# Expert 0's rows from an early gather and one-hot products; its weight splits in the output projection; experts chosen by a sorted eight

### Which function is being tuned?

```python
x = x + jnp.einsum('bsd,de->bse', mixed, w_out)          # output projection
h2 = rmsnorm(x, norm_ffn_g)
return x + hier_moe(h2, rgw, rgb, rew, reb, w1, w3, w2)
...
def hier_moe(h, gw, gb, ew, eb, w1, w3, w2):             # 1024 tokens, 32 experts
    g_logits = jnp.einsum('td,dg->tg', xt, gw) + gb      # 4 groups
    g_sel = jnp.argmax(g_logits, axis=-1)
    e_logits = (jnp.einsum('td,de->te', xt, ew) + eb).reshape(t, N_GROUPS, EXPERTS_PER_GROUP)
    e_in_group = jnp.take_along_axis(e_logits, g_sel[:, None, None], axis=1)[:, 0]
    top_v, top_i = lax.top_k(e_in_group, TOP_K_INNER)    # 2 experts of the chosen group
    ...
    def expert_block(args):
        xb, e = args
        return (jax.nn.silu(xb @ w1[e]) * (xb @ w3[e])) @ w2[e]
```

### Which lines change?

- `choose` takes the best group and the two best experts from VectorE's `max` and `max_index` (the eight largest, sorted) where a reduce, a compare with the falling index and another reduce were done three times.
- For tiles 0 to 5, expert 0's tokens are found inside the last tile's output projection (`early_slots`, `early_tokens`); GpSimd gathers these rows then, and slots that are not yet filled read a row of zeros that is added to `h2_rows`.
- TensorE turns the gathered rows by a product with the identity and adds the rows of tiles 6 and 7 by products of `h2` with a one-hot matrix (`first_rows`), all into the same two PSUM banks, which two products with zeros open.
- The last tile's `h2` is made by ScalarE (scale) and GpSimd (gain) where VectorE did it.
- Three of expert 0's four up blocks are split in tiles 3 to 6 of the output projection, into four new buffers `w0_hi` that share the memory of all four `wd` buffers. The down blocks of experts 0 and 1, of which three were loaded in the output projection, are loaded when expert 0's up products release that memory; expert 2's up loads stand between them.
- `tok_of` is made before the gates, and `blocks_of_experts` moves from the first expert to the last.

```diff
 def route
+        row = t * P + (t >= EARLY)
+        sp.dma_start(s.h2_rows[row:row + P, :], h2[t % 2][:, :]).then_inc(h2_stored[t % 2], 16)
         if t in (1, 3, 5):
             sp.wait_ge(out_ready, 2 * t + 2)
             s.load_a(sp, 0, 0, t // 2)
-            if t < 5:
-                s.load_b(sp, 0, 0, t // 2)
-            else:
-                s.load_b(sp, 1, 1, 0)
-        sp.wait_ge(s.xg_in[0], 16)
         for q in range(2, 4):
             s.load_a(sp, 1, 1, q)
-        s.load_b(sp, 1, 1, 1)
+        for q in range(4):
+            sp.wait_ge(s.a_used, q + 1)
+            if q < 2:
+                s.load_b(sp, 0, 0, q)
+            s.load_a(sp, 2, 0, q)
+        for q in range(2):
+            s.load_b(sp, 1, 1, q)
...
+        pool.wait_ge(out_ready, 2 * EARLY + 2)
+        pool.memset(blank[:, :].bitcast(F32), 0.0).then_inc(blank_set, 1)
+        pool.wait_ge(tok0_ready, 1)
...
+        pool.indirect_dma_start(xg0[:, :], None, s.h2_rows[0:ZERO_ROW + 1, :],
+                                bass.IndirectOffsetOnAxis(ap=tok0[:, 0:1].bitcast(U32), axis=0)
+                                ).then_inc(s.xg_in[0], 16)
+        pool.wait_ge(scaled, 1)
+        pool.tensor_tensor(last, last, gain[:, :], ALU.mult).then_inc(h2_ready, 1)
         pool.wait_ge(s.tok_ready, 1)
-        for j in range(2):
-            pool.indirect_dma_start(s.xg[j][:, :], None, s.h2_rows,
+        for k in range(2):
+            pool.wait_ge(h2_stored[k], 16 * NT // 2)
+        pool.indirect_dma_start(s.xg[1][:, :], None, s.h2_rows,
...
 choose (VectorE)
-            first(lgg, NG, col(0), col(1))
-            link(nc.vector.tensor_scalar(og[:, :], t2[:, 0:NG], col(1), -1e30, ALU.not_equal, ALU.mult))
+            link(nc.vector.max(top_g[:, :], lg[:, t, 0:8]))
+            link(nc.vector.max_index(at_g[:, :], top_g[:, :], lg[:, t, 0:8]))
+            link(nc.vector.tensor_scalar(og[:, :], iota_e[:, PAD:8], at_g[:, 0:1], -1e30, ALU.not_equal, ALU.mult))
...
-            first(e1[:, :], NE, col(3), col(1))
-            link(nc.vector.tensor_scalar(hot[:, 0, t, :], t2[:, :], col(1), None, ALU.is_equal))
-            link(nc.vector.scalar_tensor_tensor(out=e1[:, :], in0=hot[:, 0, t, :], scalar=-2e30, in1=e1[:, :],
-                                                op0=ALU.mult, op1=ALU.add))
-            first(e1[:, :], NE, col(4), col(1))
+            link(nc.vector.max(top_e[:, :], e1[:, :]))
+            link(nc.vector.max_index(at_e[:, :], top_e[:, :], e1[:, :]))
+            link(nc.vector.tensor_scalar(hot[:, 0, t, :], iota_e[:, :], at_e[:, 0:1], None, ALU.is_equal))
...
 tensor
+        def early_tokens():
+            for t in range(EARLY):
+                ins = nc.tensor.matmul(psum[0:CAP, 7, 384:385], oh_early[:, t, :], tok_z[:, t:t + 1],
+                                       start=(t == 0), stop=(t == EARLY - 1))
+            ins.then_inc(tok0_summed, 1)
+            for b in range(2):
+                nc.tensor.matmul(psum[:, b, 0:4 * CAP], hot_m[:, 0, 0:4, :].rearrange("p t e -> p (t e)"),
+                                 blank[:, :], start=True, stop=False)
+        def first_rows(rows, hots, stop=False):
+            for c in range(KC):
+                ins = nc.tensor.matmul(psum[:, c // 4, (c % 4) * CAP:(c % 4 + 1) * CAP],
+                                       rows[:, c * P:(c + 1) * P], hots, start=False, stop=(stop and c % 4 == 3))
+            return ins
...
+        positions(EARLY, EARLY + 1)
         logits(NT - 1, 1)
+        pe.wait_ge(s.xg_in[0], 16)
+        first_rows(xg0, s.ident[0:CAP, 0:CAP])
+        pe.wait_ge(oh_ready, 2)
+        first_rows(h2[EARLY % 2], oh_late[0][:, :])
+        pe.wait_ge(assigned, 1)
+        positions(EARLY + 1, NT)
+        pe.wait_ge(oh_ready, 3)
+        pe.wait_ge(h2_ready, NT)
+        first_rows(h2[(EARLY + 1) % 2], oh_late[1][:, :], stop=True).then_inc(s.x_turned, 1)
         pe.wait_ge(hot_ready, 1)
         tokens(0, EARLY)
-        pe.wait_ge(assigned, 1)
-        positions(EARLY, NT)
 def experts
 scalar (first expert)
-                act.wait_ge(s.tok_ready, 1)
-                for q in range(1, 3):
-                    high_a(0, 0, q)
-                nc.scalar.activation(table[:, :], s.totals[:, 0:1], ACT.Sigmoid)
                 x_high(0, 0, True)
                 high_a(0, 0, 3)
-                high_a(0, 1, 0, first=True)
+                high_a(0, 1, 0)
+                act.wait_ge(s.routed, 1)
+                nc.scalar.activation(table[:, :], s.totals[:, 0:1], ACT.Sigmoid)
                 x_high(0, 1, True)
 vector (first expert; x_low(0, 0) is now in route, after place)
-                dve.wait_ge(s.gather_out, 1)
-                low_a(0, 0, 0)
-                low_a(0, 0, 1)
-                x_low(0, 0)
-                low_a(0, 0, 2)
                 low_a(0, 0, 3)
                 low_a(0, 1, 0)
                 x_low(0, 1)
-                blocks_of_experts()
```

More of the change, by code:

```diff
@@ L12 @@
 from contextlib import ExitStack
+from functools import partial
 import concourse.bass as bass
@@ L46 @@
 N_OV = (2 * SEQ - NE) // CAP
+EARLY = 6
+ZERO_ROW = EARLY * P
 SLOTS = (NE + N_OV) * CAP
@@ L176, in build @@
         s.select, s.taken = select, taken
-        s.h2_rows = dram("h2_rows", [SEQ, DM])
+        s.h2_rows = dram("h2_rows", [SEQ + 1, DM])
         s.shifted = dram("shifted", [P, NH, 768])
@@ L192, in build @@
         attend(nc, a, s)
-        s.sem = late_sem = sem
+        s.sem = late_sem = s.spare = sem
         fresh = [sem(f"fresh{i}") for i in range(48)]
@@ L210, in build @@
         s.asg = sb("asg", [P, 8, 2, NT], 203.125)
-        s.late_ready, s.gather_out = sem("late_ready"), sem("gather_out")
+        s.late_ready, s.routed = sem("late_ready"), sem("routed")
         s.late = {n: sb("late_" + n, shape, at) for n, shape, at in (
@@ L222, in build @@
         s.xg = [sb(f"xg{i}", [CAP, DM], 64 + 4 * i) for i in range(2)]
-        s.a_high, s.a_low = sem("a_high"), sem("a_low")
+        s.a_high, s.a_low, s.a_used = sem("a_high"), sem("a_low"), sem("a_used")
+        s.w0_hi = [sb(f"w0_hi{q}", [P, 2048], 128 + 8 * q, F32R) for q in range(4)]
         s.xg_in = [sem(f"xg_in{i}") for i in range(2)]
@@ L1839, in route @@
     iota_e = sb("iota_e", [P, NE], 173)
-    iota_r = sb("iota_r", [P, NE], 173.125)
     iota_c = sb("iota_c", [P, CAP], 173.25)
@@ L1844, in route @@
     v = sb("r_v", [P, 24, NT], 175.25)
-    lg = sb("lg", [P, NT, NG + NE], 176)
-    e1, t1, t2 = (sb(f"r_{n}", [P, NE], 177.25 + 0.125 * k) for k, n in enumerate(["e1", "t1", "t2"]))
+    PAD = 8 - NG
+    lg = sb("lg", [P, NT, PAD + NG + NE], 176)
+    e1 = sb("r_e1", [P, NE], 177.25)
+    top_g, top_e = sb("r_top_g", [P, 8], 177.375), sb("r_top_e", [P, 8], 177.40625)
+    at_g, at_e = sb("r_at_g", [P, 8], 177.4375, U32), sb("r_at_e", [P, 8], 177.46875, U32)
     g_d, g_e = sb("g_d", [P, NT, NG], 177.625), sb("g_e", [P, NT, NG], 177.75)
@@ L1852, in route @@
     picked = sb("r_picked", [P, 2, NT, NE], 190)
+    tok_z, iota_1 = sb("tok_z", [P, NT], 174.0625), sb("iota_1", [P, CAP], 174.125)
+    oh_late = [sb(f"oh_late{i}", [P, CAP], 174.5 + 0.375 * i) for i in range(2)]
+    oh_early, near = sb("oh_early", [P, EARLY, CAP], 120), sb("near", [P, NT], 182.25)
+    zeros = sb("zero_row", [P, DM // P], 177.9375)
+    blank = sb("blank", [P, 4 * CAP], 122.25, F32R)
+    tok0, xg0 = sb("tok0", [CAP, 1], 203.625, I32), sb("xg_early", [CAP, DM], 152)
     rw_in, gain_in = sem("rw_in"), sem("gain_in")
@@ L1858, in route @@
     rw_scaled = sem("rw_scaled")
+    s.h2_stored = h2_stored
     logits_ready = sem("logits_ready")
@@ L1865, in route @@
     lg_taken = sem("lg_taken")
+    inversed, oh_ready, tok0_summed, tok0_ready = (s.spare(n) for n in ("inversed", "oh_ready", "tok0_summed", "tok0_ready"))
+    scaled = s.spare("row_scaled")
+    blank_set = s.spare("blank_set")
+    zero_set, zero_stored = s.spare("zero_set"), s.spare("zero_stored")
     def sync(sp):
@@ L1871, in sync @@
         sp.dma_start(gain_col[:, :], a["g_ffn_col"]).then_inc(rw_in, 16)
+        sp.wait_ge(zero_set, 1)
+        sp.dma_start(s.h2_rows[ZERO_ROW:ZERO_ROW + 1, :].rearrange("o (p n) -> (o p) n", p=P), zeros[:, :]
+                     ).then_inc(zero_stored, 16)
         for t in range(NT):
@@ L1882, in sync @@
                 s.load_a(sp, 0, 0, t // 2)
-                if t < 5:
-                    s.load_b(sp, 0, 0, t // 2)
-                else:
-                    s.load_b(sp, 1, 1, 0)
-        sp.wait_ge(s.xg_in[0], 16)
         for q in range(2, 4):
             s.load_a(sp, 1, 1, q)
-        s.load_b(sp, 1, 1, 1)
+        for q in range(4):
[5 more added lines that the diff above has]
+            s.load_b(sp, 1, 1, q)
     def gpsimd(pool):
         link = chained(pool, s.pool_chain)
+        pool.memset(zeros[:, :], 0.0).then_inc(zero_set, 1)
         pool.memset(eps[:, :], EPS).then_inc(const_ready, 1)
@@ L1902, in gpsimd @@
```

(169 more changed lines are left out.)

13 lines of the change are left out of this document (2 added, 11 removed).

### What did one profiled run look like?

The page is one execution under the profiler, slowest core; times in us unless marked ns, Lnnn a source line. Parts: engine busy times, 40 slices in busy tenths (PEclk is TensorE's granted clock), DMA queues, the critical chain, the costliest instruction groups (busy, mean ns, idle before and its releaser), DMA issues. The chain is left out here.

```text
span 1792.2 us, 24027 instructions
## 1 busy us (share of the span) xinstructions
PE 1689.0 (94%) x8726; PEld 1270.9 (71%) x8726; DVE 1448.2 (81%) x2069; ACT 942.9 (53%) x1217; POOL 151.6 (8%) x131
## 2 busy tenths in 40 slices
PE   7999999999999989999999999979999999999990
PEld 7768887777777767777777778757777777777760
DVE  6687869989789978766537976689989999999987
ACT  6543121133444445555565531168777877777762
POOL 1100000000000000000000000021212212121103
PEclk9999999999999999999999999989999999999995
DMA  5102132123353412312315843389999999999947
GB/s 211 66 12 82 60 106 71 59 65 88 106 190 122 150 48 70 142 54 65 124 36 182 323 151 147 140 300 387 396 399 398 406 399 407 393 403 393 403 190 285
DMA packets 76897, 359.83 MB, mean 201 GB/s; under 512 B 8876, under 2 KB 11468, under 8 KB 50444
## 3 DMA queue, kind: packets, MB, share of 16 engines
q1 hardware_dynamic: 67228, 325.14, 48.7%
q0 software_dynamic: 5888, 20.97, 3.6%
q10 hardware_dynamic: 3696, 12.59, 1.8%
HBM read 301.63 MB, written 55.98 MB: 200 GB/s over the span
## 5 line engine op out<-in xcount | busy, mean ns | idle before, releaser
L2597 DVE TENSOR_TENSOR wa_lo<-wa,w_hi 128x2048 fp32r<-128x2048 f32 x127 | 287.5, 2286 | 11.4 <-ACT w_hi L2488 10.0
L2488 ACT ACTIVATE w_hi<-wa 128x2048 fp32r<-128x2048 f32 x126 | 241.0, 1915 | 62.6 <-PE psum L2421 36.5
L1545 PE MATMUL psum<-h_hi,w_hi 128*128 128x512 f32 x512 | 211.3, 413 | 5.3 <-ACT gate_out L1230 2.7
L1545 PE MATMUL psum<-h_hi,w_lo 128*128 128x512 f32 x512 | 204.9, 400 | 0.0
L1545 PE MATMUL psum<-h_lo,w_hi 128*128 128x512 f32 x512 | 202.8, 396 | 0.0
L172 DVE MAX8 top<-sel 128x8 f32<-128x384 f32 (+5 forms) x192 | 171.3, 892 | 4.8
L170 DVE MATCH_REPLACE8 sel<-top,sel 128x384 f32<-128x384 f32 (+5 forms) x192 | 168.1, 876 | 0.0
L2389 PE MATMUL psum<-w_hi,xT_hi 128*96 128x512 f32 x508 | 162.6, 401 | 3.6 <-DVE xT_lo L2613 1.9
L2605 DVE TENSOR_TENSOR wb_lo<-wd,w_hi 128x2048 fp32r<-128x2048 f32 x62 | 139.3, 2288 | 32.1 <-ACT w_hi L2498 32.1
L2389 PE MATMUL psum<-wa_lo,xT_hi 128*96 128x512 f32 x512 | 160.1, 394 | 0.0
L2389 PE MATMUL psum<-w_hi,xT_lo 128*96 128x512 f32 x508 | 158.9, 394 | 0.0
(11 more groups left out here) (397 smaller groups left out, 3321.1 us busy)
## 6 DMA issues: line engine op xcount, KB each, us to landing
wa<-expert_up SPq DMA_DIRECT2D x128, 1024.0 KB, 10.5
wd<-expert_down SPq DMA_DIRECT2D x64, 1024.0 KB, 10.6
w<-w_gate SPq DMA_DIRECT2D x32, 512.0 KB, 4.2
gate_pre<-gate_out SPq DMA_DIRECT2D x64, 256.0 KB, 3.0
gate<-gate_pre SPq DMA_DIRECT2D x32, 512.0 KB, 6.0
ys<-yo ACTq DMA_DIRECT2D x31, 384.0 KB, 6.9
w<-w_T SPq DMA_DIRECT2D x18, 512.0 KB, 3.7
ys<-zeros SPq DMA_DIRECT2D x7, 1152.0 KB, 5.9
```

Source lines behind the costliest of these rows:

```text
L1545: ins = nc.tensor.matmul(psum[:, 7, :], w[:, k, :], x[:, k, half * 512:(half + 1) * 512], start=(n == 0), stop=(n == BURST - 1))
L2488: nc.scalar.activation(hi_a(j, q, first).rearrange("p c m n -> p (c m n)"), wa[j][q][:, :, :, :].rearrange("p c m n -> p (c m n)"), ACT.Co ...
L2597: nc.vector.tensor_tensor(wa_lo[j][q][:, :, :, :].rearrange("p c m n -> p (c m n)"), wa[j][q][:, :, :, :].rearrange("p c m n -> p (c m n)" ...
```

### How long did it take before?

| | |
|---|---|
| time, median of 3 runs | 1797.69 us (1796.96 to 1798.66) |
| span of the profiled execution | 1792.2 us |
| TensorE busy | 1689.0 us (94%) |
| VectorE busy | 1448.2 us (81%) |
| ScalarE busy | 942.9 us (53%) |
| chain that ended last: up products (L2389), down products (L2421) | 20%, 10% |
| last output projection product to first expert product | about 1156.7 to 1179.2 us of the span |

### What did the forecast say?

TensorE was taken to wait on a serial chain before expert 0, then be full to the experts' end. Starting expert 0 10 us earlier, less 1 us for expert 1's rows, gave 9 us: 1788.7 us, between 1785.5 and 1794.5.

### Faster or slower?

Run time stayed within half a per cent, up by 0.18%.

The changed kernel takes 1800.68 us (median) where the kernel before takes 1797.53 us: a ratio of 1.0018, 95% interval 1.001 to 1.0026. That is 3 us slower, where 9 us faster was forecast. The profiled execution of the changed kernel has a span of 1798.9 us.

What follows compares the result with a forecast made beforehand.

Steps and rivals of the forecast that it cites:

- weight splits moved into the output projection: In the output projection: splitting expert 0's weights there fills idle time; no cost was put in the sum.
- The start of expert 0, about 10 us earlier: After the last output projection product: expert 0's first product starts at about 1169 us instead of 1179.2, 10 us earlier.
- The gather for expert 0: Between the choice and expert 0's products: the gather, 6.36 us long, is taken off the serial chain.
- one group of eight row products at 2.5 us: Ahead of expert 0: eight products replace the transposes (1.55 us) and take an estimated 2.5 us.
- The choice of experts, 1.5 us less: On VectorE after the last tile's logits: about five small operations fewer, put at 1.5 us saved.
- The last row tile: Ahead of expert 0's row products: ScalarE and GpSimd make the last tile's rows meanwhile, in time; no cost.
- The early products on a full TensorE, 1 us: In the output projection: added products on a full TensorE delay the last tile by an estimated 1 us.
- The 1 us for expert 1's rows: In the experts: 1 us taken off the gain for a wait on expert 1's rows, whose gather has less lead.
- The full DMA engines as the way to the other side: Expert loop: late weight loads stall TensorE and return the whole gain, GpSimd's multiply adds, 1799 us; slower had chance 0.04.
- The later `blocks_of_experts`: At the last expert: the moved `blocks_of_experts` is hidden behind the last products, at no cost.

### Why was the prediction wrong?

**The main cause.** The change is slower because ScalarE, within the output projection, waits for a load. The split of expert 0's third weight block into its two parts was put at tile 5 of eight, and the load of that block is issued only when tile 5's normed rows have been sent to be stored (1133.13 us); the two blocks before it had been loaded a tile or more ahead of their splits. ScalarE stood 7.47 us at the split, and tile 5's copies out of PSUM came behind it in ScalarE's program. TensorE stood 4.55 us at the logits that read these copies, and then ran at half clock until about 1148. Between tile 5's transposes and the start of tile 7 the changed kernel needed 16.16 us, the kernel before 8.17 us. With this one split moved one tile later the kernel took 1792.6 us, ratio 0.9977 (0.9965 to 0.9988) to the kernel before; with the wait alone added to the kernel before, that one took 1807.1 us, ratio 1.0055 (1.0039 to 1.007).

**The step that failed.** The prediction said that the weight splits moved into the output projection fill idle time. ScalarE was indeed busy for only 6.3 of the 40 us from 1120 to 1160 us in the kernel before, but idle time of an engine is no place for work whose input is not there yet: the split is ahead of other work in that engine's program, and its wait is theirs. The sum took a price of zero for the move; it was 8.0 us. The load and store lines of the diff gave the order, and the trace of the kernel before had the times: this load issued at 1132.7 us and landed 6.0 us later, 4.5 us after tile 5's copies had started (1134.2 us).

**The start of expert 0, about 10 us earlier.** This term of the sum was mis-sized, by 6 us. The forecast put the last output projection product 1 us later, at about 1157.5 us, and expert 0 at 1169, so 11.5 us between them where the kernel before needed 22.69 us; the changed kernel needed 17.46 us. The stretch became 5.2 us shorter, not 11.2. The gather for expert 0 did leave the path, as forecast: TensorE does not wait for it. But the forecast followed VectorE's choice, put positions behind it and then one group of eight row products at 2.5 us, and left out what else TensorE has to do there. In the trace that group is 16 passes and takes 3.73 us at half clock, the groups for the gathered rows and for tile 6 take 6.37 us ahead of the positions, and the token numbers of the other experts, 2.85 us, stand ahead of expert 0 on TensorE, longer than the two splits (1.8 us) that run beside them. In the kernel with the moved split and the last rows on VectorE, leaving out tile 6's group made the stretch 3.53 us shorter, 14.30 in place of 17.83 us: TensorE, which in the kernel before was busy for only 5.8 of the 20 us from 1160 to 1180 us, became the limit when it was given the work.

**The choice of experts, 1.5 us less.** The mechanism was right: in tile 6 the choice from its logits to the settled pair takes 2.3 us (1162.27 to 1164.58), where the kernel before needed 3.6 us for one (tile 7, 1160.01 to 1163.63). In the last tile, the one that counts, it took 4.2 us (1171.60 to 1175.77), since a compare in it was held up by GpSimd's multiply. This cost nothing: with the multiply given back to VectorE and the split moved, the kernel took 1792.74 us against 1792.6 us with the split moved alone, since TensorE came later than the choice. The last row tile was in time, as forecast: the multiply ended at 1174.43 us, and its products began at 1179.16.

**The early products on a full TensorE, 1 us.** These find expert 0's first tokens and open its PSUM banks. They took 1.40 us (0.94 for the token numbers, 0.46 for the two products with zeros). With the split moved, tile 7 from its positions to its last logits was 16.19 us against 14.78 us before, just this. In the trace of the change it was 17.78 us, with TensorE's clock at half for part of it.

**The 1 us for expert 1's rows.** It did not come: expert 1's transposes follow expert 0's second block in the chain with no wait.

**The full DMA engines as the way to the other side.** The forecast priced a queue that never catches up at the whole gain. The weight loads did land later (18.1 us after their issue in the median, 10.5 us in the kernel before), but from expert 0's first product to the end the changed kernel needed 613.3 us and the kernel before 613.0 us. The slower side came true by another way.

**The later `blocks_of_experts`.** That it hides behind the last products agrees with the same 613.3 and 613.0 us; no run tests it alone.

Added up from the forecast of 9 us faster: 8.0 us for the wait, 6.0 us for the last stretch, 0.4 us more for the early products and 1.6 us for the clock, less the 1 us set aside for expert 1's rows, make 6.0 us slower, and the two traces differ by 6.1 us from tile 5 to the end. With the wait gone, the sum of what was measured is +1.4 us for the early products and -5.3 us for the last stretch: 3.9 us faster, and the kernel with the split moved was 3.8 us faster by its medians.

### What carries over to other kernels?

Before work is moved into an engine's idle time, look up when its input is issued and lands, and what stands behind it in that engine's program; a wait of one engine is handed on to all that its later instructions feed. When a chain is taken off one engine and given as work to another, add up the other engine's whole queue in that stretch, at the clock that it has there, and not just the last product of it.

### What did the runs show of the hardware that was not expected?

- **A stop cost about twice its length.** TensorE stood 4.55 us in the changed kernel and 3.45 us in the kernel before with the wait alone, and the stretch lost 8.0 us in both. The rest is half clock after the stop, from about 1141 to 1148 us, and in the other kernel from 1144 to 1154 us.
- **A fall of the clock with no gap in the records.** From 1162 to 1164 us of the changed kernel the granted clock of TensorE (PEclk, 1.00 is full speed) is 0.50, with TensorE busy 2.00 of 2 us in this and the three windows of 2 us ahead of it. What it did just before were 12 passes of one column, two products with zeros and 16 logits passes of 36 columns. In the kernel with the split moved one tile later the same work stood in the same order, and the granted clock was 1.00 in each 2 us from 1149 to 1157. What makes the difference was not found.
- **Busy at half clock.** In the last stretch TensorE is recorded busy 2.00 of 2 us with row products and still has a granted clock of 0.50, in the changed kernel at 1174 to 1176.
- **A short compare held up by GpSimd.** VectorE's compare of 4 elements took 2.09 us while GpSimd multiplied 128 x 1024 elements in 2.35 us, and 0.23 us without that multiply. The Trainium skill, "SBUF — State Buffer", section "Who interferes with whom", says that the two engines share a pair of ports which one instruction holds to its end, and that `tensor_scalar` is among the operations that can take it, where its operands allow a two-port mode; the trace agrees with the holding, since the compare ends at 1174.46, with the multiply at 1174.43, and does not show the mode.
